# Layer norms of a two-layer block by row tile, in two VectorE passes, with the last down products reordered

## What was changed

ScalarE no longer touches x in a norm. For each tile VectorE takes statistics and aggregate, computes (x - mean) * gain in one instruction while ScalarE takes the square root of that tile, takes the reciprocal, and computes x * rstd + bias in a second one; tile 0 goes through all of this before tile 1. The semaphores count two steps a norm in place of one. On TensorE the last six pieces of the down products of a feed-forward, (item, tile), run in the order (21,0) (22,0) (21,1) (23,0) (22,1) (23,1) in place of (21,0) (21,1) (22,0) (22,1) (23,0) (23,1).

```diff
--- before.py
+++ after.py
@@ -375,7 +375,7 @@
         hss, hr = tiny(64), tiny(64)
         cst, cmv, cr = tiny(24), tiny(8), tiny(4)
         nmax, nms, rsum, rinv = tiny(4), tiny(4), tiny(4), tiny(4)
-        lst, lmv, lrs, lnb = tiny(24), tiny(4), tiny(2), tiny(2)
+        lst, lmv, lrs = tiny(24), tiny(4), tiny(2)
         sp = tiny(48)
         lmv3 = lmv.rearrange("p (t c) -> p t c", c=2)
         cmv3 = cmv.rearrange("p (t c) -> p t c", c=2)
@@ -496,8 +496,6 @@
         dve_order = sem("dve_order")
         std_ready = sem("std_ready")
         xn_ready = sem("xn_ready")
-        lnb_ready = sem("lnb_ready")
-        ln_scaled = sem("ln_scaled")
         x_new = sem("x_new")
         conv_done = sem("conv_done")
         lat_ready = sem("lat_ready")
@@ -578,7 +576,7 @@
             for k in ("norm1", "lat", "heads", "conv", "norm2"):
                 STD[k, l] = n_std.take() + 1
         for i in range(4):
-            STD["ln", i] = n_std.take() + 1
+            STD["ln", i] = n_std.take(2)
         XNEW, n_x = {}, Count()
         for l in range(LAYERS):
             for k in ("out", "exp"):
@@ -596,7 +594,7 @@
             for k in ("heads", "conv"):
                 STAT[k, l] = n_stat.take() + 1
         for i in range(4):
-            STAT["ln", i] = n_stat.take() + 1
+            STAT["ln", i] = n_stat.take(2)
         GD = {}
         n_gd = Count()
         for l in range(LAYERS):
@@ -1088,6 +1086,16 @@
             pe.wait_ge(lru_h, DC)
             rows(r.wo, r.out, xb)
 
+            def down(f, i, t):
+                for h in range(2):
+                    last = mm(wbank(f.down + t)[:, h * 512:(h + 1) * 512], fgT[:, i % 3, t * P:(t + 1) * P],
+                              W(f.items[i])[:, 2048 + h * 512:2048 + (h + 1) * 512],
+                              start=(i == 0), stop=(i == FJ - 1), skip_group_check=True)
+                if i == FJ - 1:
+                    last.then_inc(wide_full[(f.down + t) % WIDE], 1)
+                elif t == 1:
+                    last.then_inc(down_done, 1)
+
             def ffn(f, have):
                 x_columns(f.xt, have)
                 for j in range(FJ + 2):
@@ -1107,16 +1115,18 @@
                     if j >= 2:
                         i = j - 2
                         pe.wait_ge(ffn_g, FJ * f.l + i + 1)
-                        for t in range(2):
-                            for h in range(2):
-                                last = mm(wbank(f.down + t)[:, h * 512:(h + 1) * 512],
-                                          fgT[:, i % 3, t * P:(t + 1) * P],
-                                          W(f.items[i])[:, 2048 + h * 512:2048 + (h + 1) * 512],
-                                          start=(i == 0), stop=(i == FJ - 1), skip_group_check=True)
-                            if i == FJ - 1:
-                                last.then_inc(wide_full[(f.down + t) % WIDE], 1)
-                        if i < FJ - 1:
-                            last.then_inc(down_done, 1)
+                        if i < FJ - 3:
+                            down(f, i, 0)
+                            down(f, i, 1)
+                        elif i == FJ - 3:
+                            down(f, i, 0)
+                        elif i == FJ - 2:
+                            down(f, i, 0)
+                            down(f, i - 1, 1)
+                        else:
+                            down(f, i, 0)
+                            down(f, i - 1, 1)
+                            down(f, i, 1)
 
             ffn(pl.ffn[0], XNEW["ln", 0])
             a = pl.stick
@@ -1415,12 +1425,9 @@
                 lru_projection(i)
 
             def layer_norm(i):
-                act.wait_ge(stat_ready, STAT["ln", i])
-                A(lrs[:, :], lmv3[:, :, 1], ACT.Sqrt, bias=K("ln_eps")).then_inc(std_ready, 1)
-                act.wait_ge(lnb_ready, i + 1)
                 for t in range(2):
-                    A(x[:, t, :], x[:, t, :], ACT.Identity, scale=lrs[:, t:t + 1], bias=lnb[:, t:t + 1])\
-                        .then_inc(ln_scaled, 1)
+                    act.wait_ge(stat_ready, STAT["ln", i] + t + 1)
+                    A(lrs[:, t:t + 1], lmv3[:, t, 1:2], ACT.Sqrt, bias=K("ln_eps")).then_inc(std_ready, 1)
 
             def ffn(f):
                 x_columns(f.xt)
@@ -2055,19 +2062,16 @@
                     for h in range(2):
                         v = did(V.bn_stats(lst[:, 12 * t + 6 * h:12 * t + 6 * h + 6],
                                            x[:, t, h * 512:(h + 1) * 512]))
-                need(v)
-                for t in range(2):
-                    ins = V.bn_aggr(lmv3[:, t, :], lst[:, 12 * t:12 * t + 12])
-                ins.then_inc(stat_ready, 1)
-                dve.wait_ge(std_ready, STD["ln", i])
-                v = did(V.reciprocal(lrs, lrs))
-                need(v)
-
-                V.scalar_tensor_tensor(lnb, lmv3[:, :, 0], -1.0, lrs, ALU.mult, ALU.mult).then_inc(lnb_ready, 1)
-                for t in range(2):
-                    dve.wait_ge(ln_scaled, 2 * i + t + 1)
-                    need(did(V.tensor_tensor(x[:, t, :], x[:, t, :], lnrow[:, i, 0, :], ALU.mult)))
-                    V.tensor_tensor(x[:, t, :], x[:, t, :], lnrow[:, i, 1, :], ALU.add).then_inc(x_new, 1)
+                    need(v)
+                    V.bn_aggr(lmv3[:, t, :], lst[:, 12 * t:12 * t + 12]).then_inc(stat_ready, 1)
+                    dve.wait_ge(stat_ready, STAT["ln", i] + t + 1)
+                    v = did(V.scalar_tensor_tensor(x[:, t, :], x[:, t, :], lmv3[:, t, 0:1], lnrow[:, i, 0, :],
+                                                   ALU.subtract, ALU.mult))
+                    dve.wait_ge(std_ready, STD["ln", i] + t + 1)
+                    u = did(V.reciprocal(lrs[:, t:t + 1], lrs[:, t:t + 1]))
+                    need(u)
+                    V.scalar_tensor_tensor(x[:, t, :], x[:, t, :], lrs[:, t:t + 1], lnrow[:, i, 1, :],
+                                           ALU.mult, ALU.add).then_inc(x_new, 1)
 
             def ffn(f):
                 V.memset(hpad[:, :, :, :].rearrange("p b g t -> p (b g t)"), 0.0).then_inc(ffn_pad, 1)
```

## What the kernel has to compute

```python
def layer_norm(x, g, b):
    mu = jnp.mean(x, -1, keepdims=True); xc = x - mu
    var = jnp.mean(xc * xc, -1, keepdims=True)
    return xc * lax.rsqrt(var + LN_EPS) * g + b

def conv_ffn(x, w_up, conv_w, conv_b, w_down):      # 1024 -> 2 x 3072 -> 1024
    h = causal_depthwise_conv(x @ w_up, conv_w, conv_b)
    return (gelu(h[..., :D_FF]) * h[..., D_FF:]) @ w_down

def second_block(x, ...):                            # layer 0: RG-LRU, layer 1: stick-breaking attention
    for layer in range(2):
        mix = rg_lru_block(x, ...) if layer == 0 else stick_breaking_attention(x @ wq, k, v) @ wo
        x = layer_norm(DN_ALPHA * x + mix, ln_g[layer, 0], ln_b[layer, 0])
        x = layer_norm(DN_ALPHA * x + conv_ffn(x, ...), ln_g[layer, 1], ln_b[layer, 1])
    return x
```

## Where the time went without the edit

| what | value |
|---|---|
| time, median of 3 runs | 3757.06 us (3748.95 to 3757.89) |
| profiled execution: its time, its span | 3757.15 us, 3755.3 us |
| busy: TensorE, VectorE, ScalarE, GpSimd | 82%, 57%, 26%, 29% |
| mean granted TensorE clock | 0.969 of full |
| last expert update of x, start of second block's chain | about 2929 us |
| first up products after the first norm (L1100, chain of waits) | 22.95 us for 96 instructions from 3048.35 |
| later up products (L1100, chain of waits) | 6.91 us for 32 instructions |
| square root of both tiles on ScalarE, reciprocal on VectorE | 0.29 us, 0.17 us |
| loads of the key weights issued in (L710) | 3295.61 us |

### Profiler output for the unedited kernel

One profiled execution on the slowest core, in us unless ns is written; L12 is line 12 of the kernel. 1 busy time (PEld: TensorE's weight loads), 2 busy tenths in 40 slices (PEclk: granted clock), 3 DMA queues, 4 the chain that ended last, 5 costly groups with the idle time before them and its releaser, 6 DMA issues.

```text
span 3755.3 us, 34521 instructions
## 1 busy us (share of the span) xinstructions
PE 3069.3 (82%) x9132; PEld 1642.0 (44%) x9132; DVE 2133.7 (57%) x4928; ACT 984.9 (26%) x2897; POOL 1098.3 (29%) x848
## 2 busy tenths in 40 slices
PE   7689998777777777777777997777777889987998
PEld 5354444222322322232244863223222657764675
DVE  5887824677667767677657126766765422213323
ACT  1240002333333333333323112433332310023101
POOL 0200001555555555555511004555555000000000
PEclk9899999999999999999998999999999999998999
DMA  6125523999999999999941339999999324341343
GB/s 250 67 85 206 214 85 152 422 422 422 422 421 422 419 422 422 422 419 422 422 182 45 113 119 377 422 422 422 422 422 421 149 106 155 143 157 39 135 151 112
DMA packets 133023, 1037.42 MB, mean 276 GB/s; under 512 B 14768, under 2 KB 14896, under 8 KB 16304
## 3 DMA queue, kind: packets, MB, share of 16 engines
q0 software_dynamic: 110592, 805.36, 51.6%
q1 hardware_dynamic: 22320, 230.70, 16.3%
HBM read 1034.94 MB, written 1.05 MB: 276 GB/s over the span
## 4 chain that ended last, share of the span: by engine, by line
PE 42%; DMA 33%; DVE 9%; issue 8%; ACT 4%; POOL 2%; POOLq 0%; ACTq 0%; DVEq 0%; SPq 0%
DMA hT_b<-in_uv_tab,arena 28%; PE ring L1100 9%; PE ring L927 7%; PE wide L1017 6%; PE wide L945 5%; PE wide L1112 4%; DMA arena<-in_uv_tab,arena 4%; PE ring L1054 3%; PE ring L932 2%; POOL hT_b L1541 2%; PE ring L973 2%; DVE arena L1620 2%; DVE arena L1705 1%; PE ring L735 1%; ACT arena L1366 1%
## 5 line engine op out<-in xcount | busy, mean ns | idle before, releaser
L1017 PE MATMUL wide<-arena 128*128 128x512 f32 x2304 | 1074.6, 610 | 351.8 <-ACT arena L1366 351.8
L1541 POOL DMA_INDIRECT arena<-in_uv_tab,arena x576 | 779.3, 1353 | 648.2 <-PE wide L1017 556.7
L1975 DVE CUSTOM_DVE_ANT_0 arena<-arena,xn 128x1024 f32<-128x1024 f32 x576 | 704.0, 1224 | 383.9 <-DMA arena<-in_uv_tab,arena 371.4
L1017 PEld LDWEIGHTS wide<-arena 128*128 128x128 f32 x2304 | 418.1, 191 | 980.0 <-ACT arena L1366 558.7
L1017 PE MATMUL wide<-hT_b,arena 128*128 128x512 f32 x768 | 358.4, 610 | 119.5 <-ACT arena L1366 119.5
L1357 ACT ACTIVATE arena<-arena 128x2 f32<-128x2 f32 x384 | 78.7, 205 | 1226.1 <-DVE arena L1975 1226.1
L1100 PE MATMUL ring<-hT_b,wbuf 128*128 128x256 f32 x1536 | 343.7, 383 | 2.4 <-ACT hT_b L1378 2.4
L1541 POOL DMA_INDIRECT hT_b<-in_uv_tab,arena x192 | 260.0, 1354 | 227.2 <-PE wide L1017 178.5
L1100 PEld LDWEIGHTS ring<-hT_b,wbuf 128*128 128x128 f32 x1536 | 295.2, 192 | 62.0 <-issue 23.2
L1975 DVE CUSTOM_DVE_ANT_0 hT_b<-hT_b,xn 128x1024 f32<-128x1024 f32 x192 | 234.9, 1224 | 147.3 <-DMA hT_b<-in_uv_tab,arena 147.3
L1017 PEld LDWEIGHTS wide<-hT_b,arena 128*128 128x128 f32 x768 | 139.3, 191 | 337.9 <-ACT arena L1366 197.7
(11 more groups left out here) (268 smaller groups left out, 3056.1 us busy)
## 6 DMA issues: line engine op xcount, KB each, us to landing
wbuf<-in_w_ffn SPq DMA_DIRECT2D x48, 1536.0 KB, 6.3
wbuf<-in_w_mod_rows SPq DMA_DIRECT2D x44, 1024.0 KB, 5.1
wbuf<-in_w_m SPq DMA_DIRECT2D x16, 2048.0 KB, 8.2
arena<-in_uv_tab,arena POOLq DMA_INDIRECT x576, 12.5
wbuf<-in_w_out SPq DMA_DIRECT2D x4, 2048.0 KB, 7.6
wbuf<-in_w_query SPq DMA_DIRECT2D x4, 2048.0 KB, 7.7
wbuf<-in_lru_in SPq DMA_DIRECT2D x4, 2048.0 KB, 11.7
wbuf<-in_w_a SPq DMA_DIRECT2D x4, 1344.0 KB, 12.0
```

Source lines behind the costliest of these rows:

```text
L1017: last = mm(wbank(g)[:, h * 512:(h + 1) * 512], dg[:, k % SLOTS, :], uv[k % SLOTS][:, D + h * 512:D + (h + 1) * 512], start=False, stop=False,
L1541: nc.gpsimd.indirect_dma_start(uv[k % SLOTS], None, w["uv_tab"], bass.IndirectOffsetOnAxis(ap=ixf[:, par, k:k + 1], axis=0))\
L1975: V.tensor_tensor_reduce(u, u, xn[:, t, :], 1.0, 0.0, ALU.mult, ALU.add, dots[:, par, k:k + 1]).then_inc(dot_done, 1)
```

## Forecast, written ahead of the run

The bound was a chain of waits alternating between TensorE and the layer norms, during which TensorE waits for x. Savings of 2 x 4.3 + 2 x 1.3 = 11.2 us led to 3746 us, 3739 to 3751 in 8 cases of 10.

## Timing with the edit

The edit hardly moved the run time (-0.21%).

| | kernel before | changed kernel |
|---|---|---|
| median | 3754.26 us (8 runs, 3748.95 to 3757.89) | 3744.91 us (8 runs, 3742.76 to 3750.16) |
| ratio of the runs | | 0.9979, 95% interval 0.9969 to 0.9989 |
| profiled execution: span | 3755.3 us | 3743.0 us |

The ratio stands for 7.9 us (0.0021 x 3754.26), with an interval of 4.1 to 11.6 us; the two medians lie 9.4 us apart, and the profiled pair 12.3 us.

The account below looks back on a forecast made before the run.

Parts of the forecast that it names:

- Norms after the projections: First and third norm: tile 0 fits into TensorE's time, tile 1 takes 6.7 us instead of 11.0, saving 4.3 us, twice.
- Norms after the feed-forward: Second and fourth norm: VectorE limits from the first tile on, 10.9 us instead of 12.2, saving 1.3 us, twice.
- The passes themselves: VectorE in each norm: 1.22 us per pass, 0.14 per one-tile aggregate, 5.45 per tile after the feed-forward.
- New order of the last products: End of feed-forward: brings nothing; TensorE stalls 1.8 us at item 22, tile 0 full as now, tile 1 1.7 us later.
- The feared delay of the key weights: Before the attention: key weights released up to 3.4 us later hold it up; part of the way to no gain.
- The prediction's way to no gain: Three stages after norms pay 2 to 3 us of slow start again and late key weights hold up attention: 3759 us.
- TensorE's slow start after a norm: Stages after a norm: 22.95 us for 96 instructions where 20.7 is usual; may shrink or grow, counted as zero.

## Afterwards

### Why the prediction was right, and what it left at zero

The main cause: what follows each of the four norms, TensorE's next products or at the end the store of the result, waits for x, and VectorE finishes the second tile of x sooner, by 4.27, 1.31, 4.27 and 1.29 us, together 11.1 us. Two things bring this about: VectorE no longer waits 1.67 us in each norm for ScalarE (0.36 for the square root, 1.31 for the pass over x), and in the norms after the projections tile 0's passes no longer stand in the way of tile 1. The prediction had 2 x 4.3 + 2 x 1.3 = 11.2 us and 3746 us; 3744.91 us was measured, with a ratio of 0.9979 (0.9969 to 0.9989) to the kernel before, which is 7.9 us with an interval that reaches 11.6. That the time was met to 1.1 us is in part luck: the prediction counted down from the 3757.06 us of three runs, and the eight runs of the comparison have a median of 3754.26 us, so that the same sum would give 3743 us. The size of the norms is the part that was foreseen.

- Norms after the projections, predicted 6.7 us from tile 1's start in place of 11.0: measured 6.75 and 11.02. Tile 0 is done in the 14 us in which TensorE computes tile 1. It needs both halves of the change: by tile but with the old arithmetic it was 8.55 us, in two instructions but with both tiles' statistics first 9.34 us. So having tile 0 out of the way is worth 2.5 us (11.02 - 8.55), and doing without ScalarE's pass 1.8 us more (8.55 - 6.75).
- Norms after the feed-forward, predicted 10.9 us in place of 12.2: measured 10.9 in place of 12.2. Here tile 1 is full before VectorE has finished tile 0, so what counts is how long VectorE takes for both. It gained by waiting less and not by working less: the 1.67 us of waits for ScalarE are gone, and its own part grew from 10.5 to 10.9 us. By tile with the old arithmetic the norm took 14.5 us, because those waits, which the old kernel met once for both tiles, then come once in each tile. That is why the order by tile without the new arithmetic left the whole kernel at a ratio of 0.9997 (0.9987 to 1.0006).
- The passes themselves, taken as 1.22 us from the passes of the kernel before: the new two-operation pass took 1.28 us, but the next instruction, where it needs nothing of it, starts 1.20 us after it. An aggregate of one tile took 0.21 us where the prediction had 0.14. These small differences cancel: a tile takes 5.42 us from start to start, where 5.45 was predicted. The Trainium skill, in "VectorE: DVE Perf Modes", section "The TRN2 errata — SBUF-src ops pay a fixed extra latency per instruction", has (N + 151) / 0.96 GHz for a float32 tensor-tensor add, which is an estimate of 1.224 us for 1024 elements; the plain add and multiply of the traces, 1.22 to 1.23 us, agree, and the new pass with its per-row scalar lies 0.06 us above.
- New order of the last products, predicted to bring nothing because TensorE stalls for a gated product that VectorE has not made: right. The stall was 1.66 us (1.8 predicted). With and without the new order tile 0 was taken 9.0 us after the last group of products began, and the changed kernel with the old order kept its gain, with a ratio of 0.9974 (0.9963 to 0.9986) to the kernel before. Put into the old kernel alone, the new order made each of these two norms 1.0 us longer, because tile 1 comes 1.7 us later and VectorE waits 0.89 us for it. In the changed kernel VectorE is busy with tile 0 at that time, so it costs nothing.
- The feared delay of the key weights: they were issued 10.8 us after the last group of products began in place of 7.3 (3296.32 - 3285.55, and 3295.61 - 3288.28), the 3.4 us later that the prediction allowed for. The first attention product still waited for ScalarE's copy of x, and the stage was 1.2 us shorter than before, so no cost shows. The prediction's way to no gain, this delay together with 2 to 3 us of slow start in each of three stages, adds up by its own terms to at most 3758 us and not 3759. The weights held nothing up, and the three slow starts together became shorter and not longer.
- TensorE's slow start after a norm was counted as zero, with the word that it may shrink or grow. In the profiled pair the stages between the norms were 2.3 us shorter in the changed kernel, so zero was not what happened there. This is the step with no number behind it, and one that blurs the measured gain. The feed-forward, from its first up product to tile 0's pass, took 249.98 us at a granted clock of 0.69 in its first 10 us, 248.92 at 0.80, 248.31 at 0.86 and 246.92 at 1.00: in all twelve feed-forwards of the six kernels it is 246.9 us plus 10 us times what the clock lacks of 1, to within 0.1 us, with either order of the products. The start after the first norm was at 0.80 in the kernel before and at 1.00 in the kernel with the new product order alone, which runs the same instructions up to there. So this term differed by 2.0 us between two executions of the same instructions, and by up to 3.1 us a feed-forward over all twelve.
- That the runs gave 7.9 us and the norms 11.1 is within the interval, and what differs besides is of that size: in six profiled executions the expert block, which no edit touched, ended between 2925.6 and 2932.6 us, and the kernel before had a median of 3754.26 us in the eight runs of the comparison and of 3756.65 us in 28 later ones. The clock is part of it: of those 28 runs, the eight with a mean granted clock of 0.966 or 0.967 of full took 3757.6 to 3761.5 us, the seven with 0.970 or 0.971 took 3748.7 to 3757.0 us. Averaged over the runs this clock was 0.9684 in the kernel before, 0.9700 in the changed one and between 0.9691 and 0.9708 in the four variants that were also measured (old product order, new product order alone, by tile with the old arithmetic, both tiles' statistics first). That hints at shorter slow starts in all five, but it is a mean over the whole launch, and whether an edit brings them is open.

### What to carry to other kernels

In this kernel the order by tile paid where the first tile's turn fell into time that VectorE had to spare, and it cost little where the chain had no wait for another engine left in it (10.9 us after the feed-forward, against an estimate of 10.6 us with both tiles' statistics first and the old product order). With such waits in the chain, two tiles in alternation shared them, and going tile by tile lost 2.3 us a norm. So take the waits out of a chain first, and order it by tile then. Reordering products so that one tile is full earlier needs their inputs earlier too: look at what releases the moved product before counting the shift. When a change is worth a few microseconds of thousands, read it from the stretches between fixed points of two traces, and let the whole time only say that nothing contradicts it.

### What the runs showed of the hardware

TensorE's clock had dropped to its lower level, 1.2 GHz, by the end of each of the first three norms: in the kernel before and in the changed one, the eight transposes of tile 1 took 1.97 us at a granted clock of 0.50, against 1.04 us for eight that ran right behind a row of products. That was so whether TensorE had paused for 8.7 us ahead of the first norm's transposes (before) or, with tile 0's transposes moved ahead, for 6.0 us. How much of the following products still ran at the lower level was anything from none of them (granted clock 1.00) to about 6.2 of the first 10 us (0.69 over the 10 us, and 0.50 throughout the first 6), which costs 3.1 us. It did not go by the length of the pause: after a pause of 4.72 us at the third norm the changed kernel started at 0.86, the same kernel with the old product order at 0.69. The rows of the latter, the transposes of tile 1 and the first 10 us of products behind them:

```profile
3480.57 1.97 PE L733 MATMUL ring<-const,x 128*128 128x128 f32 x8 [4.72 <-DVE x L2063]
...
3483.81:3493.81 10.00, 10.00 (x32) 8.31 (x33) 0.00 (x0) 0.00 (x0) 0.00 (x0) 0.69 0.39 166
```

After the same first norm it was 0.80 in the kernel before and 1.00 with only the order of the last products changed, two kernels that are the same up to there; in the second the clock had come back while tile 1's transposes ran (1.70 us for the eight). The Trainium skill, in "TensorE: Matmul & The Clock Gate", section "What's actually happening", states that how many matmuls run cold, that is at the lower level, varies between runs of one kernel. By that rule this share can't be forecast from the program, and the traces agree (1.00 and 0.80).

An instruction of VectorE that does not depend on the one before it starts some 0.08 us before that one ends (1.28 us passes followed after 1.20 us), while one that waits on a semaphore for it starts some 0.04 us after the end.
